# Expert gate in one ScalarE function: Silu in place of Sigmoid and a VectorE product

**Profile.** How to read it: one execution, slowest core, us unless ns; L and a number is a source line. 1 busy time by engine, 2 the same in 40 slices (tenths; PEclk the granted TensorE clock), 3 DMA queues, 4 the chain that set the end, 5 groups by cost and what they waited for, 6 DMA issues and landing times.

```text
span 1328.2 us, 28926 instructions
## 1 busy us (share of the span) xinstructions
PE 1098.5 (83%) x11215; PEld 535.3 (40%) x11216; DVE 293.1 (22%) x808; ACT 213.6 (16%) x487; POOL 94.7 (7%) x197
## 2 busy tenths in 40 slices
PE   4989999989798666666998999987669699969995
PEld 1768885654444111111344444442113244424442
DVE  0245434243321000000122111121001012101222
ACT  1331123230211000000111111110001011101212
POOL 8000000010000000000000000000000000000000
PEclk9889999779699877777999999998778899989997
DMA  9532219744999999999999979999999999999484
GB/s 351 204 111 73 104 66 334 301 168 138 415 420 421 422 422 422 422 422 422 422 422 422 422 287 423 410 424 421 422 421 422 422 422 422 422 421 421 205 342 163
DMA packets 81264, 458.17 MB, mean 345 GB/s; under 512 B 6950, under 2 KB 8064, under 8 KB 32048
## 3 DMA queue, kind: packets, MB, share of 16 engines
q1 hardware_dynamic: 74816, 419.49, 77.4%
q10 hardware_dynamic: 4976, 33.10, 6.0%
q0 software_dynamic: 1440, 5.13, 1.1%
HBM read 455.58 MB, written 2.11 MB: 345 GB/s over the span
## 4 chain that ended last, share of the span: by engine, by line
PE 52%; SPq 18%; DMA 15%; DVE 9%; issue 3%; ACT 2%; ACTq 1%; DVEq 0%
PE bank L1814 18%; SPq L357 14%; DMA raw<-in_w_gate_up 11%; PE bank L1827 9%; PE bank L1394 8%; SPq L361 3%; PE bank L1787 3%; PE bank L1723 2%; DMA odd<-in_w_gate_up 2%; PE bank L1836 2%; DMA raw<-in_w_ada 2%; DVE ups L1309 1%; PE bank L1359 1%; DVE aT L1314 1%; DVE gated L1296 1%
## 5 line engine op out<-in xcount | busy, mean ns | idle before, releaser
L1814 PE MATMUL bank<-raw,xT 128*32 128x512 f32 x1600 | 218.4, 678 | 84.4 <-DMA raw<-in_w_gate_up 68.4
L1814 PE MATMUL bank<-odd,xT 128*32 128x512 f32 x1664 | 205.3, 633 | 42.2 <-DMA odd<-in_w_gate_up 42.2
L1296 DVE TENSOR_TENSOR gated<-bank,bias_i 128x256 f32<-128x256 f32 x51 | 21.7, 425 | 707.4 <-PE bank L1836 707.4
L1814 PEld LDWEIGHTS bank<-raw,xT 128*32 128x32 f32 x1600 | 50.1, 115 | 234.6 <-DMA raw<-in_w_gate_up 136.4
L1827 PE MATMUL bank<-raw,aT 128*32 128x256 f32 x2016 | 118.9, 380 | 20.4 <-DVE aT L1314 20.1
L1814 PEld LDWEIGHTS bank<-odd,xT 128*32 128x32 f32 x1664 | 54.8, 112 | 175.9 <-issue 93.0
L541 POOL TENSOR_TENSOR gatehot<-onehot,gates 128x128 f32<-128x128 f32 x102 | 54.9, 557 | 905.4 <-PE bank L1803 883.3
L1394 PE MATMUL bank<-hT,raw 128*128 128x256 f32 (+1 forms) x496 | 115.0, 391 | 1.7 <-ACT hT L594 1.7
L797 ACT ACTIVATE evg<-bank 128x512 f32<-128x512 f32 x51 | 30.4, 597 | 528.9 <-PE bank L1814 528.9
L1394 PEld LDWEIGHTS bank<-hT,raw 128*128 128x128 f32 (+1 forms) x496 | 94.2, 192 | 20.0 <-issue 5.2
L1827 PE MATMUL bank<-dn,aT 128*32 128x256 f32 x1248 | 73.2, 381 | 22.6 <-DVE aT L1314 21.0
(11 more groups left out here) (385 smaller groups left out, 887.5 us busy)
## 6 DMA issues: line engine op xcount, KB each, us to landing
raw<-in_w_gate_up SPq DMA_DIRECT2D x128, 1024.0 KB, 28.4
odd<-in_w_gate_up SPq DMA_DIRECT2D x128, 1024.0 KB, 26.5
raw<-in_w_down SPq DMA_DIRECT2D x49, 1024.0 KB, 27.3
dn<-in_w_down SPq DMA_DIRECT2D x48, 1024.0 KB, 28.1
raw<-in_w_down ACTq DMA_DIRECT2D x31, 1024.0 KB, 9.1
raw<-in_w_ada SPq DMA_DIRECT2D x12, 2048.0 KB, 10.5
raw<-in_w_in SPq DMA_DIRECT2D x7, 2048.0 KB, 8.1
raw<-in_w_out SPq DMA_DIRECT2D x2, 2048.0 KB, 13.0
```

The source lines that it names most:

```text
L1296: body.step("gate", tt(gated[:, :, :, :], turned[:, :, 0:2, :], bias_i[:, :, 0:2].unsqueeze(3).to_broadcast([P, 4, 2, CAP]), ALU.add))
L1814: g = mm(bank[0][j * CAP:(j + 1) * CAP, :], xT[:, u % 2, u // 2, :], gu_slab(u, p)[:, j * NC:(j + 1) * NC], start=u == 0, stop=u == KT - 1)
```

**Old kernel.**

| what | value |
|---|---|
| median of 3 runs | 1331.23 us |
| profiled execution, its own time | 1329.89 us |
| its span | 1328.2 us |
| mean granted TensorE clock | 0.905 of full speed |
| PE busy | 1098.5 us (83%) |
| DVE busy | 293.1 us (22%) |
| ACT busy | 213.6 us (16%) |
| HBM read over the span | 455.58 MB, mean 345 GB/s |
| gate and up matmuls (line 1814), mean of one | 678 ns and 633 ns |
| down matmuls (line 1827), mean of one | 380 ns and 381 ns |

**Reference program.**

```python
def expert_block(args):
    xblk, e = args
    gu = xblk @ w_gate_up[e] + b_gate_up[e]
    gate = jnp.minimum(gu[:, :D_EXPERT], SWIGLU_LIMIT)              # 7.0
    up = jnp.clip(gu[:, D_EXPERT:], -SWIGLU_LIMIT, SWIGLU_LIMIT)
    act = gate * jax.nn.sigmoid(SWIGLU_ALPHA * gate) * (up + 1)     # 1.702
    return act @ w_down[e] + b_down[e]
```

**Modification.** ScalarE computes Silu(1.702 x gate) = 1.702 x gate x sigmoid(1.702 x gate) in place of sigmoid(1.702 x gate). The product of gate and up on VectorE is left out, and the factor 1.702 is taken out by the scale of the copy of the down result. The number of counted VectorE steps of an item falls from 5 to 4.

```diff
--- before.py
+++ after.py
@@ -42,7 +42,7 @@
 CAP = P // CT
 NQ = D // CT
 MAXB = T // CAP
-KSTEPS = 5
+KSTEPS = 4
 NI = NE + T * TOPK // CAP
 RING = 6
 NADA = 6 * D // NC
@@ -788,7 +788,7 @@
 
                 act_e.wait_ge(S("dn_mm"), 4 * i + 4)
                 act_e.wait_ge(S("scattered"), i + 1)
-                a.activation(evy[:, :], bank[1][:, 0:NQ], ACT.Copy).then_inc(S("y_ev"), 1)
+                a.activation(evy[:, :], bank[1][:, 0:NQ], ACT.Copy, scale=1.0 / ALPHA).then_inc(S("y_ev"), 1)
 
             def take_gu(i):
 
@@ -816,7 +816,7 @@
             def sigmoid(i):
 
                 act_e.wait_ge(S("gate_ready"), i + 1)
-                a.activation(sig[:, :, :, :], gated[:, :, :, :], ACT.Sigmoid, scale=ALPHA).then_inc(S("sig_ready"), 1)
+                a.activation(sig[:, :, :, :], gated[:, :, :, :], ACT.Silu, scale=ALPHA).then_inc(S("sig_ready"), 1)
 
             def item(i):
                 take_gu(i)
@@ -837,7 +837,7 @@
             take_xT(0)
             act_e.wait_ge(S("init_mm"), 1)
             act_e.wait_ge(S("items_ready"), 5)
-            a.activation(sig[:, 0, 0, 0:1], ident[:, 0:1], ACT.Sigmoid)
+            a.activation(sig[:, 0, 0, 0:1], ident[:, 0:1], ACT.Silu)
             with act_e.Fori(0, NE // 2 - 1) as q:
                 after = act_e.value_load(first_item[0:1, bass.ds(2 * q, 1)], min_val=0, max_val=NI)
                 for p in range(2):
@@ -1304,11 +1304,8 @@
 
                 dve.wait_ge(S("tr_ev"), i + 2)
                 body.step("clip", ts(ups[:, :, :, :], ups[:, :, :, :], 1.0 - LIMIT, 1.0 + LIMIT, ALU.max, ALU.min))
-                dve.wait_ge(S("gate_ready"), i + 1)
+                dve.wait_ge(S("sig_ready"), i + 1)
                 body.wait("clip")
-                body.step("prod", tt(ups[:, :, :, :], gated[:, :, :, :], ups[:, :, :, :], ALU.mult))
-                dve.wait_ge(S("sig_ready"), i + 1)
-                body.wait("prod")
                 if not isinstance(i, int):
                     dve.wait_ge(S("dn_mm"), 4 * i)
                 tt(aT[:, :, :, :], sig[:, :, :, :], ups[:, :, :, :], ALU.mult).then_inc(S("aT_ready"), 1)
```

**Effect.** New time over old: 0.9897, so faster.

The changed kernel took 1310.92 us (median of 4 runs, 1307.89 to 1319.1) beside 1327.76 us for the kernel before (median of 4 runs, 1321.59 to 1331.44). The ratio estimated from these executions is 0.9897, 95% interval 0.9853 to 0.9941: faster, by 1.0%. (It isn't the quotient of the two medians, which is 0.9873.) The predicted 1320.6 us had the direction right, but its range of 1315 to 1327 us lies above the measured time.

What follows compares the result with a forecast made beforehand. Full DMA queues were taken to bound most of the expert phase, and the VectorE chain two stretches: 5.8 us saved in the middle plus 4.8 us at the end, 10.6 us off 1331.2, gives 1320.6 us, range 1315 to 1327.

Steps and rivals of the forecast that it cites:

- The saving of one item: VectorE chain between an item's turn and its down product: without the gate-up product, the last product starts 0.53 us sooner.
- its gap of 0.12 us: On VectorE, the last product would start 0.12 us after the clip ends, as it did after the product of gate and up.
- Silu's cost: On ScalarE, Silu costs what Sigmoid does, 0.42 us, and the scale in the copy of the down result costs nothing.
- The middle stretch: Eleven back-to-back items from 633 us to a buffer release shorten the 10.2 us DMA hole by 5.8 us; later weights come sooner.
- The last stretch: From 1181 us to the end, nine items run with no wait for weights and save 4.8 us.
- The other items: Between about 330 and 1235 us, experts with one item wait for weights, so the saving there turns into more waiting.
- the level from which the sum started: The time of the kernel before, taken as 1331.2 us, from which the 10.6 us sum was subtracted.

Runs made afterwards that it cites:

- run 487: Not a run label: the text says that both kernels, before and changed, execute 487 ScalarE instructions each.

**Why the gain was predicted well and the time was not.**

The main cause of the measured outcome: one 128x256 VectorE product less on the chain between an item's turn and its down product, worth 0.55 us an item, in the 20 of 51 items whose compute sets the time: eleven up to the release of a weight buffer that ends a hole in the loads (5.8 us), and the last nine (4.3 us). A small pause in the loads that closed as well brought 0.9 us more. Together that is the 11.0 us by which the expert phase, from the first load of the experts' w_down to the issue of the output, became shorter (997.57 to 986.60 us). With Silu kept and one VectorE operation put back in every item, the kernel took 1329.1 us beside 1326.6 us for the kernel before (ratio 1.0011, interval 0.9987 to 1.0034); without that operation, 1315.1 us.

- **The saving of one item.** Predicted 0.53 us, with Silu as cheap as Sigmoid and the scale for nothing. Measured 0.55 us: from the start of the clip to the down product 1.43 us before, 0.88 us after, and Silu at 416 ns as Sigmoid was. Predicted was also that the last product would keep its gap of 0.12 us, now behind the clip. This isn't what happened: the gap fell to 0.03 us, and the product took 0.51 in place of 0.44 us on the chain. The sum of the two is nearly the same.
- **Silu's cost.** The Trainium skill, "ScalarE: Activation LUTs", section "Step-by-step: what each stage is for", says that an element costs the same whatever the function is. By that rule nothing changes on ScalarE, and this trace agrees, with 416 ns for both. The same page of the Trainium skill, section "Table sets: the hidden batching unit", has Copy in every set, so that a Silu among copies needs no table switch; the trace agrees too: both kernels load 12 tables of 1.28 us at the same places, one ahead of the first item and the next for the last square root behind the last item, with none between, and run 487 ScalarE instructions each.
- **The middle stretch.** Predicted: eleven items shorten the hole in the transfers of about 10 us by 5.8 us, and all later weights come that much sooner. The hole went from 9.9 to 4.4 us, and the burst of loads that ends it came 5.8 us sooner, measured from the start of the expert phase. The burst at the start of the last stretch came 6.6 us sooner. With the operation put back in 13 items of this stretch alone, the kernel was 5.9 us slower (1321.0 against 1315.1 us), and the loads were as late at the end of the hole as at the start of the last stretch (7.1 us, of which eleven items make 6.0 and chance about 1.1): the two items behind the hole added nothing. The mechanism was right, and the term 0.9 us too small, as a second pause was left out: from 855 to 870 us the loads ran at 396 GB/s before and at 422 GB/s after.
- **The last stretch.** Predicted 9 x 0.53 = 4.8 us. Measured 4.3 us between the two traces and 4.0 us (1319.1 against 1315.1 us) with the operation put back in the last nine items alone. The prediction had no wait for weights in this stretch, and that failed in a small part: the faster items caught up with a load, and the down product near 1212 us waited 0.6 us for it.
- **The other items.** Predicted to turn the saving into waiting for weights. With the operation put back in the 29 items that stand in neither stretch (0 to 10 and 24 to 41), the kernel took 1315.2 us, as without it (1315.1 us), and the expert phase was 0.4 us longer: shown.
- **The step that failed: the level from which the sum started.** The prediction took 10.6 us from 1331.2 us, a median of three executions, as if that were the time of the kernel to the microsecond. In 29 later executions the kernel before had a median of 1326.6 us, from 1321.7 to 1332.5, so the start was 4.6 us too high. Then the first four executions of the changed kernel gave 1310.9 us, where six later ones gave 1315.1 us: another 4.2 us. No run here separates the two samples by a cause, and the first four spread over 11.2 us (1307.9 to 1319.1 us), so this is put down to the spread of single executions. The rest of the miss of 9.7 us is the gain itself: 11.5 us by the medians against 10.6 us, 0.9 us. From 1326.6 us the same sum gives 1316.0 us, 0.9 us from what the changed kernel took in those six. The gain that it forecast hit this closely in part because two errors in its terms ran against each other, 0.9 us too little in the middle and 0.5 us too much at the end. The range of 12 us was centred on the wrong level, and it was little wider than the spread of single executions, 10.8 us in the kernel before, for which the sum had no term.

**What to carry to other kernels.**

A saving on an engine that is idle most of the time pays only where its chain ends last, and in a kernel like this one, with weights streamed at a full rate, that was in two kinds of places: where a backlog of compute makes the loads pause (count the items up to the release of the buffer), and after the last load has lost its hold. Multiply by the items in those stretches. Items behind the release can still run back to back on TensorE without paying: two of them got the longer chain and cost nothing.

Before a sum of 1% is subtracted from a median, look at how far single executions stand apart, and compare traces between two marks inside the part that changed: here that difference repeated to 0.01 us in the one pair of traces of the same kernel (986.60 and 986.59 us), while the whole time moved by 4 us. One pair is little: with the operation put back in items 11 to 23, about 1.1 us of such a difference was chance.

**What the runs showed of the hardware that was not expected.**

At least a part of the spread of this program comes from ahead of the expert phase, where all these kernels are the same. In seven traces the first load of w_down for the experts was issued between 320.65 and 326.32 us. In one pair of executions of the same program, 3.8 us of difference stood beside a granted TensorE clock of 0.50 (1.2 GHz) in the window from 260 to 275 us in one and 0.69 in the other, after 17.2 of 18 us of TensorE busy time in both. That the clock causes the difference was read from the windows and not tried by an experiment; an execution of the kernel with the operation put back in every item was 8 us later than these near 240 us (a ScalarE copy that starts at 239.9 and 240.1 us in these started at 247.6 us) and had a clock of 1.00 from 242 to 260 us, so it isn't the only cause.

A VectorE product of 128x256 cost 0.44 us on the chain when its start came 0.12 us after the operation before it, and 0.51 us when it came 0.03 us after: the two together were 0.56 and 0.54 us. A gap that looks like something to be won need not be.

The Trainium skill, "DMA: Bandwidth & Descriptors", section "Where 436 GB/s comes from", puts the fabric's ceiling at 435 GB/s and has the HBM side bind at about 358 GB/s for transfers between HBM and SBUF; it also calls its own 425 GB/s for a transfer of 16 MB near the fabric's rate. Here, in a program on one core, loads of 1 MB each ran at 419 to 424 GB/s in window after window of 15 us from 345 to 780 us. The measurement decides: it lies near the 435 and the 425, and not at 358.
